# Attention with the values stationary, and a recurrent layer modulated per partition

**Profile.** One profiled execution on the slowest core, in us unless ns is written; L12 is line 12 of the kernel. 1 busy time (PEld: TensorE's weight loads), 2 busy tenths in 40 slices (PEclk: granted clock), 3 DMA queues, 4 the chain that ended last, 5 costly groups with the idle time before them and its releaser, 6 DMA issues. The chain is left out here.

```text
span 2038.7 us, 33252 instructions
## 1 busy us (share of the span) xinstructions
PE 1738.8 (85%) x11224; PEld 1095.9 (54%) x11225; DVE 769.4 (38%) x1683; ACT 432.5 (21%) x801; POOL 270.6 (13%) x322
## 2 busy tenths in 40 slices
PE   4989989769999999999994699847669999999996
PEld 2768854536666666665661486213445555555553
DVE  3425633352222222212222763681434344333444
ACT  3214421001111111111110245660101111111111
POOL 2020010001111111111110340220011111111110
PEclk8999989779999999999997799978779999999998
DMA  9750052259999999999956553513749999999993
GB/s 343 252 187 1 1 190 107 107 228 374 414 418 415 415 415 406 400 396 390 395 207 275 194 129 117 186 62 155 284 191 420 419 419 415 416 415 416 416 415 123
DMA packets 122426, 587.67 MB, mean 288 GB/s; under 512 B 25690, under 2 KB 46800, under 8 KB 61184
## 3 DMA queue, kind: packets, MB, share of 16 engines
q1 hardware_dynamic: 96160, 510.18, 62.8%
q0 software_dynamic: 25920, 73.71, 9.8%
q10 hardware_dynamic: 288, 3.01, 0.4%
HBM read 584.65 MB, written 28.39 MB: 301 GB/s over the span
## 5 line engine op out<-in xcount | busy, mean ns | idle before, releaser
L1698 PE MATMUL ps<-m_wgu,m_xT 128*64 128x256 f32 x2944 | 330.8, 381 | 8.9 <-DMA m_wgu<-in_moe_w_up 7.3
L1698 PEld LDWEIGHTS ps<-m_wgu,m_xT 128*64 128x64 f32 x2944 | 253.1, 138 | 96.9 <-issue 37.9
L1956 PE MATMUL ps<-m_wgu,m_xT 128*64 128x256 f32 x2112 | 250.9, 385 | 4.3 <-DVE m_xT L2055 4.3
L1956 PEld LDWEIGHTS ps<-m_wgu,m_xT 128*64 128x64 f32 x2112 | 158.5, 138 | 98.6 <-issue 47.0
L1728 PE MATMUL ps<-mods,m_hidT 128*64 128x512 f32 x736 | 169.8, 602 | 31.6 <-ACT m_hidT L1750 20.3
L1792 DVE SCALAR_TENSOR_TENSOR m_hid<-m_act_g,m_meta,ps 128x256 f32<-128x256 f32 x46 | 22.1, 480 | 329.5 <-ACT m_act_g L1747 329.5
L2061 DVE TENSOR_TENSOR h<-h,ps 128x512 f32<-128x512 f32 x132 | 90.6, 686 | 124.2 <-PE ps L1945 123.2
L1989 PE MATMUL ps<-m_wd,m_hidT 128*64 128x512 f32 x528 | 120.6, 597 | 6.2 <-DMA m_wd<-in_moe_w_down 5.0
L1728 PEld LDWEIGHTS ps<-mods,m_hidT 128*64 128x64 f32 x736 | 58.5, 137 | 111.1 <-issue 111.1
L1896 POOL MEMSET h<- 128x1024 f32 x35 | 33.3, 953 | 522.9 <-PE ps L1934 405.5
L1642 POOL DMA_INDIRECT h<-h_rows,m_gidx x49 | 50.1, 1023 | 371.1 <-DVE m_gidx L1781 366.9
(11 more groups left out here) (428 smaller groups left out, 2816.2 us busy)
## 6 DMA issues: line engine op xcount, KB each, us to landing
m_wgu<-in_moe_w_gate SPq DMA_DIRECT2D x135, 1024.0 KB
m_wgu<-in_moe_w_up SPq DMA_DIRECT2D x135, 1024.0 KB, 11.7
mods<-in_moe_w_down SPq DMA_DIRECT2D x69, 1024.0 KB, 17.2
m_wd<-in_moe_w_down SPq DMA_DIRECT2D x66, 1024.0 KB, 8.6
c_rows<-y_rows SPq DMA_DIRECT2D x8, 2048.0 KB, 16.3
mods<-in_ada_w SPq DMA_DIRECT2D x14, 1024.0 KB, 5.0
mods<-in_ada_w POOLq DMA_DIRECT2D x11, 1024.0 KB, 5.3
mods<-in_lru_w_in SPq DMA_DIRECT2D x10, 1024.0 KB, 7.3
```

Of the source, the lines that this page charges most:

```text
L1698: last = pe.matmul(g.ps[half[s], GU, a * FE:(a + 1) * FE], xT[:, k, half[s]], wgu[:, bufs[s][0], bufs[s][1], a, k, :], start=(k == 0), sto ...
L1956: last = pe.matmul(g.ps[half[s], GU, a * FE:(a + 1) * FE], xT[:, k, half[s]], wgu[:, q, s, a, k, :], start=(k == 0), stop=(k == KD - 1))
```

**Starting point.**

| what | before |
|---|---|
| median of 3 runs | 2043.62 us (2038.61 to 2047.23) |
| profiled execution, its span | 2040.56 us, 2038.7 us |
| PE, DVE, ACT, POOL busy | 85%, 38%, 21%, 13% |
| granted PE clock, slices 5 to 9 of 51 us (counted from 0) | 8, 9, 7, 7, 9 tenths |
| first scores, last scaling into `o` (starts) | 152.7 us, 271.1 us |
| turning of `o` (starts), first product with `w_o` | 272.1 to 281.9 us, 282.3 us |
| last product with `w_o` (start) | 345.7 us |

**Reference program.**

```python
h = rms_norm(x, norm1_g) * (1 + sc1) + sh1          # hc likewise, with the context's shift and scale
# layer 0: 16 query heads, 4 key/value heads of 64, a window of 128 for latents, a sink logit per head
p = softmax_with_sink(concat([s_loc, s_ctx]), sink)  # latents see latents and context, context sees context
o = einsum('bkgqs,bskd->bqkgd', p, v)
x = x + g1 * (o.reshape(B, S, 1024) @ w_o)
# layer 1
proj = h @ w_in                                      # 2 x 1280 columns; context needs the second half alone
u = depthwise_conv(proj[..., 1280:])
y = ((h_lat[0] + h_lat[1]) * gelu(proj[..., :1280])) @ w_out
x = x + g1 * y
# after each mixer
x = x + g2 * moe_ffn(rms_norm(x, norm2_g) * (1 + sc2) + sh2)
```

**Change tried.** In QKV ScalarE rounds the second weight chunk after the first half of the rows. In attention the values are stationary (64 columns for each of two key/value heads, in the two halves of the array) and the turned probabilities of four heads move, 512 columns at a time, once for every eight units; the output comes out transposed into `oT`. The reciprocal sums are turned, spread over the partitions by small products and multiplied in from there. The turning of `o` goes, and `w_o` is loaded during attention. In the second layer shift and scale of the first norm are applied after the turning, as one scalar per partition; their broadcast rows (1 MB for each stream) are replaced by 16 values per partition and stream; the first weights of the recurrent layer are loaded in the combine phase, and the first two column blocks are multiplied for latents and context separately.

```diff
@@ QKV
-                weights_high(part_of(1))
                 for s in range(2):
                     for k in range(KD):
                         rows_high(s, k)
+                    if s == 0:
+                        weights_high(part_of(1))
...
@@ attention_phase
-        probT = sb("probT", [P, 2, TOK])
+        probT = [sb("probT", [P, HALF, TOK])[:], g.h[:].rearrange("p t (u c) -> p (t u) c", c=TOK)]
+        pick = sb("pick", [HALF, GROUP, P])
+        shareT = sb("shareT", [HALF, P])
...
-                def mix(u):
-                    t, m, s = units[u]
-                    hd = head(m, s)
-                    kvh = hd // GROUP
-                    pe.wait_ge(evac_a if u % 2 else evac_v, u // 2 + 1)
-                    if t and u % HALF == 0:
-                        pe.wait_ge(o_evac, u // HALF - 1)
+                def mix(n):
+                    t, jp = divmod(n, 2)
+                    pe.wait_ge(evac_v, HALF // 2 * (n + 1))
+                    pe.wait_ge(evac_a, HALF // 2 * (n + 1))
+                    if n:
+                        pe.wait_ge(o_evac, n)
                     j0 = first_key(t) // P
                     for j in range(j0, TILES):
-                        last = pe.matmul(g.ps[:, O_BANK + hd // HALF, (hd % HALF) * HD:(hd % HALF + 1) * HD],
-                                         probT[:, u % 2, j * P:(j + 1) * P], v[:, j, kvh * HD:(kvh + 1) * HD],
-                                         start=(j == j0), stop=(j == TILES - 1))
+                        for s in range(2):
+                            kvh = 2 * jp + s
+                            last = pe.matmul(g.ps[HD * s:HD * s + HD, O_BANK, :].rearrange("p (g c) -> p g c", c=P), v[:, j, kvh * HD:(kvh + 1) * HD],
+                                             probT[n % 2][:, s::2, j * P:(j + 1) * P], start=(j == j0), stop=(j == TILES - 1))
                     last.then_inc(mixed, 1)
+                def turn_shares(n):
+                    t, hs = n // 2, slice(n % 2 * HALF, (n % 2 + 1) * HALF)
+                    pe.wait_ge(share_s, n + 1)
+                    if n:
+                        pe.wait_ge(spread_out, n)
+                    pe.transpose(g.ps[0:HALF, R_BANK, 0:P], rowsum[:, t, hs], g.ident).then_inc(share_turned, 1)
+                def spread_shares(n):
+                    pe.wait_ge(shareT_s, n + 1)
+                    if n == 0:
+                        pe.wait_ge(picked, 1)
+                    for h in range(GROUP):
+                        last = pe.matmul(g.ps[:, R_BANK, h * P:(h + 1) * P], pick[:, h, :], shareT[:], start=True, stop=True)
+                    last.then_inc(spread, 1)
...
-                    if u:
-                        mix(u - 1)
-                mix(len(units) - 1)
+                    n = u // HALF - 1
+                    if n >= 0 and u % HALF == 2:
+                        mix(n)
+                    if n >= 0 and u % HALF == 5:
+                        turn_shares(n)
+                    if n >= 0 and u % HALF == 7:
+                        spread_shares(n)
+                mix(GROUPS_OF - 1)
+                turn_shares(GROUPS_OF - 1)
+                spread_shares(GROUPS_OF - 1)
...
+                def shares(n):
+                    t, hs = n // 2, slice(n % 2 * HALF, (n % 2 + 1) * HALF)
                     dve.wait_ge(sink_exp, n + 1)
                     dve.wait_ge(exped, HALF * (n + 1))
                     chain.link(dve.tensor_tensor(rowsum[:, t, hs], rowsum[:, t, hs], sinkexp[:, t, hs], ALU.add))
-                    chain.link(dve.reciprocal(rowsum[:, t, hs], rowsum[:, t, hs]))
-                    dve.wait_ge(mixed, HALF * (n + 1))
-                    dve.tensor_tensor(o[:, t, n % 2 * 512:(n % 2 + 1) * 512].rearrange("p (h d) -> p h d", d=HD),
-                                      g.ps[:, O_BANK + n % 2, :].rearrange("p (h d) -> p h d", d=HD),
-                                      rowsum[:, t, hs, None].to_broadcast([P, HALF, HD]), ALU.mult).then_inc(o_evac, 1)
+                    dve.reciprocal(rowsum[:, t, hs], rowsum[:, t, hs]).then_inc(share_s, 1)
+                def shares_out(n):
+                    dve.wait_ge(share_turned, n + 1)
+                    if n:
+                        dve.wait_ge(spread, n)
+                    dve.tensor_copy(shareT[:], g.ps[0:HALF, R_BANK, 0:P]).then_inc(shareT_s, 1)
+                def scaled_out(n):
+                    t, jp = divmod(n, 2)
+                    dve.wait_ge(mixed, n + 1)
+                    dve.wait_ge(spread_out, n + 1)
+                    out = oT[:, GROUP * jp:GROUP * (jp + 1), t * P:(t + 1) * P]
+                    dve.tensor_tensor(out, g.ps[:, O_BANK, :].rearrange("p (g c) -> p g c", c=P), out, ALU.mult).then_inc(o_evac, 1)
...
+                def share_rows(n):
+                    t, jp = divmod(n, 2)
+                    act.wait_ge(spread, n + 1)
+                    act.activation(oT[:, GROUP * jp:GROUP * (jp + 1), t * P:(t + 1) * P],
+                                   g.ps[:, R_BANK, :].rearrange("p (g c) -> p g c", c=P), ACT.Copy).then_inc(spread_out, 1)
...
@@ project_phase
-                if src is not None:
-                    for t in range(tiles):
-                        if t:
-                            pe.wait_ge(turned_a, t)
-                            pe.wait_ge(turned_v, t)
-                        for k in range(KD):
-                            last = pe.transpose(g.ps[:, k // 4, (k % 4) * P:(k % 4 + 1) * P], src[:, t, k::KD], g.ident)
-                        last.then_inc(turned, 1)
...
@@ NormRows.dve, combine_phase
+        if self.gain is None:
+            dve.tensor_scalar(h, g.x[:, t, :], g.rstd[:, t:t + 1], None, ALU.mult).then_inc(self.ready, 1)
+            return
...
-                def load_mods():
-                    for dst, stream, a, b in MOD_LOADS1[0:2]:
-                        sp.dma_start(g.mod_slots(dst, b - a), g.mod_source(1, stream, a, b)).then_inc(mod_in, 16)
+                for stream in range(2):
+                    sp.dma_start(g.mcol[:, stream, :, :], g.mod_rows[1, stream, 0:2 * D].rearrange("(m p k) -> p m k", p=P, k=KD)).then_inc(g.mcol_in, 16)
...
+                for c in range(LruWeights.RAW):
+                    g.lru_in.load(sp, c)
...
@@ lru_in_phase
+                def project(n, tok):
+                    pe.wait_ge(lo_s, n + 1)
+                    for k in range(KD):
+                        for m, (wp, h) in enumerate(((w_hi, h_hi), (w_hi, h_lo), (w_lo, h_hi))):
+                            last = pe.matmul(g.ps[:, n % BANKS, tok], wp[:, n % (LOW if m == 2 else SPLIT), k, :], h[:, k, tok],
+                                             start=(k == 0 and m == 0), stop=(k == KD - 1 and m == 2))
+                    return last
+                for s in range(2):
+                    pe.wait_ge(h_split, KD * (s + 1))
+                    if s == 1:
+                        pe.wait_ge(par_in, 80)
+                        pe.transpose(g.ps[:, 7, 0:PAR], praw[:], g.ident[0:PAR, 0:PAR]).then_inc(par_turned, 1)
+                    for n in range(LOW):
+                        last = project(n, slice(s * SEQ, (s + 1) * SEQ))
+                        if s == 1:
+                            last.then_inc(done, 1)
...
+                def rows_high(s):
+                    act.wait_ge(hturned, 2 * s + 2)
+                    for k in range(KD):
+                        if k // 4 == 1:
+                            act.activation(mod_rows_of(s, k), turned(s, k), ACT.Identity,
+                                           bias=g.mcol[:, s, 0, k:k + 1], scale=g.mcol[:, s, 1, k:k + 1]).then_inc(mod_a, 1)
+                    for k in ACT_FIRST:
+                        if k // 4 == 1:
+                            act.wait_ge(mod_a, 4 * s + k - 3)
+                        else:
+                            act.wait_ge(mod_v, 4 * s + k + 1)
+                        act.activation(h_hi[:, k, s * SEQ:(s + 1) * SEQ], mod_rows_of(s, k), ACT.Copy).then_inc(h_high, 1)
...
+                weights_high(0)
+                act.wait_ge(g.mcol_in, 32)
                 rows_high(0)
+                weights_high(1)
...
+                def rows_low(s):
+                    dve.wait_ge(hturned, 2 * s + 2)
+                    for k in range(4):
+                        dve.tensor_scalar(mod_rows_of(s, k), turned(s, k),
+                                          g.mcol[:, s, 1, k:k + 1], g.mcol[:, s, 0, k:k + 1], ALU.mult, ALU.add).then_inc(mod_v, 1)
+                    for n, k in enumerate(ACT_FIRST):
+                        dve.wait_ge(h_high, KD * s + n + 1)
+                        part = (slice(None), k, slice(s * SEQ, (s + 1) * SEQ))
+                        dve.tensor_tensor(h_lo[part], mod_rows_of(s, k), h_hi[part].bitcast(F32), ALU.subtract).then_inc(h_split, 1)
...
@@ backbone
-                o = sb("o", [P, TILES, QD])
-                attention_phase(g, qT, kT, v, o)
+                oT = sb("oT", [P, KD, TOK])
```

(177 more changed lines are left out.)

25 lines of the change are left out of this document (8 added, 17 removed).

**Predicted.** TensorE was taken to bound the attention stage. Savings of 15 (attention) + 7 (its end) + 4.5 (QKV) + 10 (combine and recurrent input) = 36.5 us gave 2007 us, range 1993 to 2025.

**Effect.** The kernel needs nearly the same time, 0.31% less.

The changed kernel takes 2037.44 us (median of 20 runs) against 2043.64 us before (20 runs): a ratio of 0.9969, 95% interval 0.9960 to 0.9977. The profiled execution after has a span of 2033.9 us, before 2038.7 us.

| stretch | before, us | after, us | difference |
|---|---|---|---|
| first QKV product (start) | 46.0 | 40.9 | -5.1 |
| first scores (start) | 152.7 | 150.1 | -2.6 |
| first to last scores | 112.3 | 118.5 | +6.2 |
| last scores to first product with `w_o` | 17.3 | 14.2 | -3.1 |
| first transfer issued in the combine stage to the turning behind it | 61.8 | 53.8 | -8.0 |

The account below looks back on a forecast made before the run.

Parts of the forecast that it names:

- the sum for attention: Attention stage: 29 us less for the value products, 9 more for spreading shares, some 5 more for waiting: 15 us saved.
- the product with the values: Attention stage: 51.4 us for 384 records becomes 96 records at 0.23 us, 22 us, 29 less.
- spreading the shares: Attention stage: adds 64 short records on TensorE at 0.134 us each, 9 us.
- waiting on VectorE and ScalarE: Attention stage: waiting on these engines in context tiles and the bursts of products costs some 5 us more.
- altered bursts of products: Attention rival: bursts leave TensorE at its lower clock longer; 250 us there costs 70 us, giving 2077 us; slower 0.02.
- a sum of lines above the stage's time: Attention stage, 152.7 to 271.8 us: TensorE's lines add up to more than the stage, so TensorE bounds it.
- The end of the stage: Before the output projection: output turning at 272.1 to 282.1 us goes, a longer tail takes back about 3: 7 us saved.
- the tail of shares: End of attention: transpose, copy, spread, copy and scale of the shares take back about 3 us.
- QKV: QKV stage: first product at 46.0 us can start near 41.5, as rows no longer wait behind second-chunk rounding: 4.5 us.
- Combine and recurrent input: Combine stage and recurrent layer's input: some 5 us, 3 us and 3 us more, less 1 for narrower products: 10 us together.
- the modulation rows ahead of them: Combine stage: 2 MB of modulation rows no longer precede most gathered rows, for which VectorE waited until 1116.5 us: some 5 us.

**Why the prediction was wrong.**

The direction was right and the size was not: 36.5 us were forecast (2007 us), 6.2 us came. The failed step is the sum for attention, which credited it with 15 us: TensorE's work was to fall by 20 us (29 less for the product with the values, 9 more for spreading the shares, which are the reciprocal softmax sums), and waiting on VectorE and ScalarE was allowed 5 us. From the first to the last product of scores the kernel became 6.2 us slower instead of 15 faster, a miss of 21.2 us. The waiting is some 10 us of it: TensorE's idle time grew by 7.3 us, and the lower clock that came with the waits, a term that the sum did not have, cost some 8 us more. The other 11 us are the saving: TensorE's work there fell by some 9 us and not by 20.

**Main cause.** The kernel gained so little because what the new attention saved on TensorE, some 9 us, it lost again, some 15 us, to waits that the change itself put into the other engines' queues. The division by the softmax sums became a chain over three engines: VectorE makes reciprocals, TensorE turns them, VectorE copies them, TensorE spreads them, ScalarE copies the result, VectorE scales. ScalarE's copy of the spread and VectorE's scaling stand at the first of the next eight units, only a unit or so behind the TensorE instruction that they depend on, though both engines run up to three units ahead of TensorE. They wait, and the row maxima and exponentials behind them in the same queue wait as well: from first to last scores VectorE stood 14.2 us at six scalings. TensorE then idles 11.1 us (3.8 before), and its mean granted clock there is 0.90 (0.98 before).

The Trainium skill says the same of the queues (PSUM — Partial Sum Buffer, section Engine vs sequencer instructions): those of ScalarE and VectorE are strictly first in, first out. The trace agrees: the next row maximum started at 235.84 us, right behind the scaling that had waited until 235.23 us.

With the same steps moved in each engine's order (ScalarE's copy three units later, VectorE's scaling five, the products with the values four) the kernel took 2016.63 us against 2044.75 before. The stretch took 99.3 us instead of 118.5, at clock 0.97, and VectorE stood at no scaling in it: 9.5 us of idle time went, some 8 us came back with the clock, and eight product records (1.9 us) now stand behind the last scores. The prediction had named altered bursts of products as the way to the lower clock and a loss; it was not the bursts: with each burst issued in two halves and the chain left in its place the kernel took 2038.1 us, at clock 0.92 in that stretch; with the chain left out and the bursts in their place the stretch took 94.1 us, at clock 0.98.

**Cheaper products: the new price was right, the saving was not.** 22 us were forecast for the product with the values. It took 27.2 us where part of it ran at the lower clock, and 12.0 + 11.2 = 23.2 us with the chain placed later, 0.24 us per record with 64 stationary columns against 43.9 / 95 = 0.46 us with 128 in the output projection. The Trainium skill (TensorEngine Tiling (Array Packing), section When to Use Tiling) gives two column tiles for 64 stationary columns; the trace agrees. The spread of the shares was put at 9 us and took 10.1.

The 51.4 us that the old product was to free are too many. They are the busy time of records that overlap records of the other lines of the stage, which before were

```profile
L640 PE MATMUL ps<-kT,qT 128*128 128x256 f32 x128 | 40.6, 400 | 0.0
...
L648 PE MATMUL ps<-table,prob 128*128 128x128 f32 x192 | 31.6, 274 | 0.0
...
L638 PE MATMUL ps<-kT,qT 128*128 128x256 f32 x64 | 21.5, 419 | 4.5 <-PEq L356 4.5
...
L639 PE MATMUL ps<-mask_bf,ident_bf 128*128 128x256 bf16 x32 | 9.0, 282 | 0.0
```

and, in the view of stretches:

```profile
152.70:272.10 119.40, 113.28 (x800) 100.33 (x800) 71.87 (x193) 56.96 (x169) 0.00 (x0) 0.97 0.00 1
```

The five lines add up to 154 us, and TensorE was busy 113.3 us. The prediction took a sum of lines above the stage's time as the sign that TensorE bounds it; that sum is this overlap, and the sign is the busy time, 113.3 of 119.4 us. Counted from each record's start to the next one on TensorE, the 384 records filled 41 us; with the chain placed later the 96 new ones fill 23 us, and turning and spreading the shares fills 11, part of it at the lower clock behind the last scores. In the stretch from first to last scores TensorE was busy 108.5 us before and 97.7 with the chain placed later, or 99.6 with the eight product records that moved behind the last scores: some 9 us less. That this stretch then comes near its forecast (13.0 us shorter, 15 forecast) is luck: the work fell by less, and the idle time fell by 2.2 us where 5 more were allowed.

**The end of the stage: 3.1 us instead of 7.** Turning the output, 10.2 us, went, but the tail of shares took back 7.1 us instead of the 3 allowed: from last scores to first product with the output weights it is 14.2 us (17.3 before). The last eight units' products cannot start until the scaling of the eight before is done, at 274.6 us, and then run at clock 0.50, 3.68 us for eight records which take 1.94 us at full clock; the whole chain of shares follows one step after another.

**QKV: 2.6 us instead of 4.5.** The first product starts 5.1 us earlier, but VectorE still has all row splits ahead of copying out the first output and so freeing its place: the fourth output waited 2.99 us, starting 4.0 us earlier than before, and soon after the products ran for some 3 us at clock 0.50, at 0.21 us per record instead of 0.12.

**Combine and recurrent input: right.** 10 us were forecast; the traces show 8.0 + 2.2 - 0.4 = 9.8. VectorE's wait for gathered rows in the second tile, put down to the modulation rows ahead of them, fell from 7.30 to 1.88 us. With only these and the QKV order changed and the attention of before, the kernel took 2032.7 us, ratio 0.9939, better than the whole change at 0.9969.

What stays open: the sum of the traced stretches is 2.6 + 9.8 - 3.1 = 9.3 us, the two profiled spans differ by 4.8. The other 4.5 us lie in two stretches in which the change leaves the work almost as it was: from the first product with the output weights to the combine stage (805.7 us before, 807.5 after) and from the last product of the recurrent input to the end (787.5 and 790.3). In one execution each with the chain placed later, with the bursts halved and with the attention of before, the first took 808.2 to 810.4 us and the second 788.2 to 788.8. So all four are longer there than before, by differing amounts; why is not shown.

**What to carry to other kernels.**

When a product is turned round to cut an engine's work, look at what the new layout asks of the steps around it: here a per-row scale became a chain of six steps over three engines. Put each step of such a chain so late in its engine's order that what it waits for is done when the engine comes to it, since one wait at the head of an in-order queue holds up all the work behind it and uses up the lookahead. Count the saving of a bottleneck engine only after checking, per group, that the engines which feed it are not made to wait for it, and take it from the busy time of the whole engine, since busy times of lines whose records overlap add up to more than the engine has.

**What the runs showed of the hardware.**

TensorE's clock went down in a stage in which it was busy most of the time and, from first to last scores, never idle for longer than 1.74 us in one piece. Stretches of 5 us after the change, and with the chain placed later:

```profile
215.00:220.00 5.00, 3.70 (x22) 2.86 (x21) 2.29 (x8) 2.32 (x6) 0.00 (x0) 0.92 0.00 0
220.00:225.00 5.00, 4.19 (x13) 2.35 (x13) 3.68 (x13) 2.79 (x11) 0.00 (x0) 0.50 0.00 0
```

```profile
215.00:220.00 5.00, 4.67 (x28) 3.35 (x27) 3.42 (x12) 3.18 (x13) 0.00 (x0) 1.00 0.01 3
220.00:225.00 5.00, 5.00 (x25) 1.75 (x23) 2.91 (x12) 2.54 (x10) 0.00 (x0) 1.00 0.00 0
```

After the first of them with 3.70 us busy the clock was at 0.50, its lower level of 1.2 GHz; with 4.67 us busy it stayed at 1.00. It is not the busy share of a stretch alone: the kernel before kept 1.00 through one with 3.75 us busy:

```profile
255.00:260.00 5.00, 3.75 (x29) 3.21 (x27) 3.56 (x14) 2.81 (x10) 0.00 (x0) 1.00 0.00 0
```

Against the run with the chain placed later, the lower clock cost some 8 us in this stage, nearly as much as the 10.2 us of idle time that the waits added.
